# An expert layer whose first three query panels multiply x scaled by its channel gain, with the norm's token factor applied to the product

## The diff under test

In the last panels of the token mixer, ScalarE now also multiplies each finished block of x by its channel gain, into PSUM and, rounded, into a buffer, and VectorE takes its low part. Two more columns of this buffer hold the shift, so that a panel's product has 258 columns: 256 of the scaled x and the product of the shift. The first three query panels multiply this buffer; VectorE then multiplies the product by the token factor (`query_by_rstd`), and ScalarE adds the shift's product as a bias. The sums of squares and the spreading of the token factor stand between the products of the first panel, and the matmuls of zeros are gone there. The normalised x is made behind that, in pieces, through three PSUM banks; ScalarE's order is: three blocks, the first query, five blocks, the table load for Gelu, and then the round with the second query. The fourth panel (`first_normalised_panel`) is the first to use the normalised x.

```diff
...
+UNSCALED = 3
+TE = T + 2
+UNSCALED_AT = {2: (0, 1, 2), 3: (3,), 4: (4,), 5: (5,), 6: (6,), 7: (7,)}
...
-PAIRS_IN_ORDER = ("conv_in", "conv_out", "sel0", "mla_in", "mla_out", "sel1")
+PAIRS_IN_ORDER = ("conv_in", "conv_out", "mla_in", "mla_out")
...
+        shared_from = (nc.sbuf_base + 31) // 32 * 32
+        unscaled = [nc.alloc_sbuf_tensor_at(f"unscaled_x_{n}", [P, KB, TE], F32R, offset=shared_from + i * KB * TE * 4)
+                    for i, n in enumerate(("hi", "lo"))]
...
+        q_by_rstd = [arena[:, 2304 + i * T:2304 + (i + 1) * T] for i in range(UNSCALED)]
+        q_bias = [arena[:, 4096 + i:4097 + i] for i in range(UNSCALED)]
...
+        x_gain = ps[5:7]
+        x_norm = [ps[5 + k % 3][:, 0:T] for k in range(KB)]
...
+        gains_ready = sem("channel_gains_ready")
+        un_hi = sem("unscaled_hi_ready")
+        un_lo = sem("unscaled_lo_ready")
+        q_scaled = sem("queries_by_rstd_ready")
...
+            def first_normalised_panel(l, stage, j, nth, bank):
+                hi_slot, lo_slot, _, n = ring(stage, j)
+                count = KB * (2 * l + 1)
+                pe.wait_ge(pan_read[l], nth)
+                pe.wait_ge(hi_done, n)
+                block = lambda k: slice(k * P, (k + 1) * P)
+                for k in range(KB):
+                    pe.wait_ge(norm_hi, count + k + 1)
+                    pe.matmul(bank[:, 0:T], w_hi[:, hi_slot, block(k)], norm_act[0][k], start=(k == 0), stop=False)
+                pe.wait_ge(lo_done, n + RAW)
+                for k in range(KB):
+                    pe.matmul(bank[:, 0:T], w_lo[:, lo_slot, block(k)], norm_act[0][k], start=False, stop=False)
+                for k in range(KB):
+                    pe.wait_ge(norm_ready, count + k + 1)
+                    mm = pe.matmul(bank[:, 0:T], w_hi[:, hi_slot, block(k)], norm_act[1][k], start=False, stop=(k == KB - 1))
+                mm.then_inc(pan_done, 1)
             def wide_u_panel(l, stage, j, unroll, it, nth, bank):
...
             def peer(l):
-                busy(SC[0], 4)
-                block_square_sum(2 * l + 2)
-                busy(SC[0], 2)
-                spread_rstd(2 * l + 2)
-                busy(SC[0], 4)
-                pe.wait_ge(s_key, 16 * (l + 1))
+                def unscaled_products(i, w, x, blocks, last=False):
+                    weights, slot = (w_hi, w_lo)[w], ring(f"sel{l}", i)[w]
+                    for k in blocks:
+                        if i == 0:
+                            pe.wait_ge((un_hi, un_lo)[x], KB * l + k + 1)
+                        mm = pe.matmul(PAN[i % 2][:, 0:TE], weights[:, slot, k * P:(k + 1) * P], unscaled[x][:, k, :],
+                                       start=(w + x + k == 0), stop=(last and k == blocks[-1]))
+                    if last:
+                        mm.then_inc(pan_done, 1)
+                def unscaled_panel(i):
+                    n, early, late = ring(f"sel{l}", i)[3], range(KB - 2), range(KB - 2, KB)
+                    pe.wait_ge(hi_done, n)
+                    if i < 2:
+                        pe.wait_ge(evac[("conv_out", "mla_out")[l]], KB + i + 1)
+                    else:
+                        pe.wait_ge(pan_read[l], i + 1)
+                    if i == 0:
+                        unscaled_products(i, 0, 0, early)
+                        unscaled_products(i, 0, 1, early)
+                        block_square_sum(2 * l + 2)
+                        unscaled_products(i, 0, 0, late[:1])
+                        pe.wait_ge(lo_done, n + RAW)
+                        unscaled_products(i, 1, 0, early)
+                        spread_rstd(2 * l + 2)
+                        unscaled_products(i, 0, 1, late[:1])
+                        unscaled_products(i, 1, 0, late[:1])
+                        unscaled_products(i, 0, 0, late[1:])
+                        unscaled_products(i, 0, 1, late[1:])
+                        unscaled_products(i, 1, 0, late[1:], last=True)
+                    else:
+                        unscaled_products(i, 0, 0, range(KB))
+                        unscaled_products(i, 0, 1, range(KB))
+                        pe.wait_ge(lo_done, n + RAW)
+                        unscaled_products(i, 1, 0, range(KB), last=True)
                 def scores(i, h, p):
...
-                    if i == 0:
-                        first_pair(norm_hi, norm_ready, KB * (2 * l + 1), lambda p: wait_u(l, f"sel{l}", p, 0, 0, p + 1))
-                    if i > 1:
+                    if i < UNSCALED:
+                        unscaled_panel(i)
+                    elif i == UNSCALED:
+                        first_normalised_panel(l, f"sel{l}", i, i + 1, PAN[i % 2])
+                    else:
+                    if i == 1:
+                        pe.wait_ge(s_key, 16 * (l + 1))
...
-            def normalise(n, l, s0):
-                for k in range(KB):
+            def normalise(n, l, s0, blocks=range(KB), of=None):
+                for k in blocks:
-                    nc.scalar.activation(act_hi[:, k * T:(k + 1) * T], act32[:, k * T:(k + 1) * T],
+                    nc.scalar.activation(act_hi[:, k * T:(k + 1) * T], act32[:, k * T:(k + 1) * T] if of is None else of[k],
             def conv_high(k):
...
-            def residual_panels(stage, after):
+            def residual_panels(stage, after, l):
...
+                    for k in UNSCALED_AT.get(i, ()):
+                        scale = mod[:, l * 48 + 32 + k:l * 48 + 33 + k]
+                        if k == 0:
+                            act.wait_ge(gains_ready, l + 1)
+                            nc.scalar.copy(x_gain[0][:, T:T + KB], mod[:, l * 48 + 24:l * 48 + 32])
+                            nc.scalar.copy(unscaled[0][:, :, T:TE],
+                                           mod[:, l * 48 + 24:l * 48 + 32].unsqueeze(2).broadcast_to([P, KB, TE - T]))
+                        if k > 1:
+                            act.wait_ge(un_lo, KB * l + k - 1)
+                        nc.scalar.activation(x_gain[k % 2][:, 0:T], xT[:, k * T:(k + 1) * T], ACT.Copy, scale=scale)
+                        nc.scalar.activation(unscaled[0][:, k, 0:T], xT[:, k * T:(k + 1) * T], ACT.Copy, scale=scale
+                                             ).then_inc(un_hi, 1)
             def gelu(l, stage, j, unroll, it, bank, slot):
...
-                normalise(2 * l + 2, l, 3)
-                warm(ACT.Gelu)
+                    if i < UNSCALED:
+                        if i == 0:
+                            normalise(2 * l + 2, l, 3, range(3), x_norm)
+                        act.wait_ge(q_scaled, UNSCALED * l + i + 1)
+                        nc.scalar.activation(q_sb[:, n % 2, :], q_by_rstd[i], ACT.Identity, bias=q_bias[i]).then_inc(pan_read[l], 1)
+                        if i == 0:
+                            normalise(2 * l + 2, l, 3, range(3, KB), x_norm)
+                            warm(ACT.Gelu)
+                        continue
...
-            residual_panels("conv_out", "sel0")
+            residual_panels("conv_out", "sel0", 0)
...
-            residual_panels("mla_out", "sel1")
+            residual_panels("mla_out", "sel1", 1)
...
-            def scale_x(n, l, s0):
+            def scale_x(n, l, s0, blocks=range(KB), to=None):
-                for k in range(KB):
+                for k in blocks:
-                    dve.scalar_tensor_tensor(out=act32[:, c], in0=xT[:, c], scalar=gain[:, k:k + 1], in1=STAT[:, T:2 * T],
+                    dve.scalar_tensor_tensor(out=act32[:, c] if to is None else to[k], in0=xT[:, c], scalar=gain[:, k:k + 1], in1=STAT[:, T:2 * T],
-            def normalised_lo(n, l, s0):
+            def normalised_lo(n, l, s0, blocks=range(KB), of=None):
-                for k in range(KB):
+                for k in blocks:
-                    dve.scalar_tensor_tensor(out=act_lo[:, c], in0=act32[:, c], scalar=mod[:, sh + k:sh + k + 1],
+                    dve.scalar_tensor_tensor(out=act_lo[:, c], in0=act32[:, c] if of is None else of[k], scalar=mod[:, sh + k:sh + k + 1],
...
-                i.then_inc(sq_summed, 1)
+                        if j == KB - 2:
+                            i.then_inc(sq_summed, 1)
+                    for k in UNSCALED_AT.get(j, ()):
+                        dve.wait_ge(un_hi, KB * l + k + 1)
+                        if k == 0:
+                            sh = x_gain[0][:, T:T + KB].unsqueeze(2).broadcast_to([P, KB, TE - T])
+                            dve.tensor_tensor(unscaled[1][:, :, T:TE], sh, unscaled[0][:, :, T:TE].bitcast(F32), ALU.subtract)
+                        dve.tensor_tensor(unscaled[1][:, k, 0:T], x_gain[k % 2][:, 0:T], unscaled[0][:, k, 0:T].bitcast(F32),
+                                          ALU.subtract).then_inc(un_lo, 1)
...
+                    dve.sem_inc(gains_ready, 1)
...
             def peer(l):
+                def query_by_rstd(i):
+                    wait_product(f"sel{l}", i)
+                    dve.tensor_copy(q_bias[i], PAN[i % 2][:, T:T + 1])
```

(15 more changed lines are left out.)

## The program it belongs to

```python
def rms_norm(x, g):
    y = xf * lax.rsqrt(jnp.mean(xf * xf, axis=-1, keepdims=True) + NORM_EPS)
    return y * g
def modulate(x, g, shift, scale):
    return rms_norm(x, g) * (1 + scale) + shift
def peer_mixer(h, w_q, subkeys, u_tab, v_tab):
    q = (xc @ w_q).reshape(C, PEER_HEADS, 2, PEER_HALF)      # 16 query panels of 1024 x 128
    s = jnp.einsum("chpd,hpnd->chpn", q, subkeys)
    ...  # top 16 of each half, top 16 of their sums, softmax
    act = gelu(einsum(u_tab[expert], xc)) * g
    return jnp.einsum("chk,chkd->cd", act, v_tab[expert])
...
x = x + g1 * token_mixer(modulate(x, tok_norm[i], sh1, sc1))
x = x + g2 * peer_mixer(modulate(x, ch_norm[i], sh2, sc2), ...)
```

## The kernel as it stood

| | |
|---|---|
| time, median of 3 | 1874.1 us (1872.29 to 1877.06) |
| the profiled execution, its own time | 1872.34 us |
| its span | 1870.6 us |
| granted TensorE clock, mean | 0.994 |
| busy PE, DVE, ACT, POOL | 99%, 76%, 53%, 56% |
| chain that ended last, by engine | PE 93%, DMA 2%, DVE 2%, ACT 1%, issue 1%, POOL 1% |
| matmuls of zeros (line 631) | 111, of 0.39 us (median) |

### One profiled run, no edit

How to read it: one execution, slowest core, us unless ns; L and a number is a source line. 1 busy time by engine, 2 the same in 40 slices (tenths; PEclk the granted TensorE clock), 3 DMA queues, 4 the chain that set the end, 5 groups by cost and what they waited for, 6 DMA issues and landing times.

```text
span 1870.6 us, 37398 instructions
## 1 busy us (share of the span) xinstructions
PE 1854.6 (99%) x12427; PEld 1645.2 (88%) x12427; DVE 1427.7 (76%) x2818; ACT 998.2 (53%) x1578; POOL 1039.0 (56%) x508
## 2 busy tenths in 40 slices
PE   9999999999999999999999999999999999999998
PEld 8999999888888888887799999988888888888887
DVE  6757898899778977797764488977887688666866
ACT  4354555555555555554455645555555555555553
POOL 3877556766776776100063575677786777772000
PEclk8999999999999999999999999999999999999999
DMA  9987657889888988887633676567787778777764
GB/s 360 363 275 244 211 137 192 231 227 250 228 236 229 280 232 236 250 278 233 228 105 94 187 233 200 126 169 182 183 206 184 191 191 221 186 191 215 228 190 139
DMA packets 222024, 399.45 MB, mean 214 GB/s; under 512 B 84192, under 2 KB 131680, under 8 KB 221536
## 3 DMA queue, kind: packets, MB, share of 16 engines
q1 hardware_dynamic: 137856, 383.21, 63.7%
q0 software_dynamic: 55296, 0.22, 7.0%
q10 hardware_dynamic: 28768, 14.68, 2.8%
HBM read 382.11 MB, written 15.93 MB: 213 GB/s over the span
## 4 chain that ended last, share of the span: by engine, by line
PE 93%; DMA 2%; DVE 2%; ACT 1%; issue 1%; POOL 1%; DVEq 0%; SPq 0%; ACTq 0%; POOLq 0%
PE bank L686 36%; PE bank L671 18%; PE bank L676 9%; PE bank L650 6%; PE bank L655 6%; PE bank L651 6%; PE bank L717 1%; PE bank L705 1%; DMA raw<-in_panels 1%; PE bank L733 1%; DMA raw<-in_v_panels 1%; PE bank L530 1%; PE bank L510 1%; POOL w_lo L1391 1%; DVE w_lo L1452 1%
## 5 line engine op out<-in xcount | busy, mean ns | idle before, releaser
L1422 POOL DMA_INDIRECT gates_of_tile<-g_t,place x384 | 759.8, 1979 | 322.4 <-DMA gates_of_tile<-g_t,place 147.7
L1030 ACT CAST w_hi<-raw 128x1024 fp32r<-128x1024 f32 (+1 forms) x603 | 630.4, 1046 | 349.9 <-PE bank L686 100.5
L1452 DVE TENSOR_TENSOR w_lo<-raw,w_hi 128x1024 fp32r<-128x1024 f32 x488 | 597.2, 1224 | 233.1 <-PE bank L686 113.4
L671 PE MATMUL bank<-act_two,w_hi 128*128 128x512 f32 x1536 | 379.3, 389 | 0.0
L1391 POOL TENSOR_TENSOR w_lo<-raw,w_hi 128x1024 fp32r<-128x1024 f32 (+2 forms) x115 | 272.1, 2370 | 137.2 <-PE bank L531 56.0
L671 PEld LDWEIGHTS bank<-act_two,w_hi 128*128 128x128 f32 x1536 | 288.3, 188 | 59.8
L686 PE MATMUL bank<-w_hi,wt_hi 128*128 128x512 f32 x1024 | 324.4, 397 | 2.5 <-DVE wt_lo L1720 1.0
L686 PE MATMUL bank<-w_lo,wt_hi 128*128 128x512 f32 x1024 | 317.9, 391 | 0.0
L686 PE MATMUL bank<-w_hi,wt_lo 128*128 128x512 f32 x1024 | 317.0, 390 | 0.0
L650 PE MATMUL bank<-act_two,w_hi 128*128 128x256 f32 x984 | 246.3, 288 | 0.0
L651 PE MATMUL bank<-act_two,w_hi 128*128 128x256 f32 x984 | 241.2, 283 | 0.0
(11 more groups left out here) (264 smaller groups left out, 1884.7 us busy)
## 6 DMA issues: line engine op xcount, KB each, us to landing
raw<-in_u_panels SPq DMA_DIRECT2D x256, 512.0 KB, 3.8
raw<-in_v_panels SPq DMA_DIRECT2D x256, 512.0 KB, 3.6
raw<-in_panels SPq DMA_DIRECT2D x81, 512.0 KB, 4.9
ada<-in_ada_rows SPq DMA_DIRECT2D x56, 512.0 KB, 4.8
arena<-in_ada_rows SPq DMA_DIRECT2D x40, 512.0 KB, 7.0
gates_of_tile<-zero ACTq DMA_DIRECT2D x2, 4096.0 KB, 21.8
arena<-gates_of_tile SPq DMA_DIRECT2D x32, 256.0 KB
gates_of_tile<-g_t,place POOLq DMA_INDIRECT x384
```

Of the source, the lines that this page charges most:

```text
L671: pe.matmul(bank[:, 0:2 * T], w_hi[:, hi_slot, w], act_two[:, :, a], start=(k == 0), stop=False, skip_group_check=True)
L1030: nc.scalar.copy(w_hi[:, slot, 0:width], raw[:, slot, 0:width]).then_inc(hi_done, 1)
L1422: pool.indirect_dma_start(grid, bass.IndirectOffsetOnAxis(place[:, n:n + 1], 0), kept[:, n:n + 1], None, compute_op=ALU.add).then_inc(adde ...
L1452: dve.tensor_tensor(w_lo[:, lo_slot, 0:width], raw[:, slot, 0:width], w_hi[:, slot, 0:width].bitcast(F32), ALU.subtract).then_inc(lo_done, 1)
```

## Measured

The edit hardly moved the run time (+0.2%).

| | before | after |
|---|---|---|
| time, median | 1874.35 us (20 runs) | 1877.28 us (20 runs, 1874.44 to 1885.05) |
| ratio | | 1.002, 95% interval 1.0012 to 1.0027 |
| span of the profiled execution | 1870.6 us | 1875.3 us |
| granted clock, mean | 0.994 | 0.992 |
| PE's wait for the second query, longest | none | 4.0 us, at both seams |

The changed kernel is slower by 0.2%, 3.7 us by the ratio (2.2 to 5.1). A "seam" here is the stretch from the end of the output panels to the expert layer's third group of scores; there is one in each layer.

The account below looks back on a forecast made before the run. TensorE was taken to bound the kernel. Delays of 0.6 us at layer 0's seam, 0.5 for its stall, 0.6 at layer 1's seam and 1.5 for its late cast sum to 3.2 us slower: 1877.3 us, range 1867.5 to 1883.5.

Parts of the forecast that it names:

- the wait for the token factor: At both seams TensorE waits behind the token factor; 4.8 us a seam, 9.6 in all, could go.
- That ScalarE's order gives it back: At each seam the second query comes late: TensorE idle over 4 us, second scores at 142.5 us, 0.6 us later.
- The stall in the output panels of layer 0: In layer 0 ScalarE scales three blocks at once and the sum into x falls behind: 0.5 us added.
- The 1.5 us of layer 1: In layer 1 scaling activations queue behind ScalarE's cast, already 4.00 us late by DMA: about 1.5 us more.
- The clock: At each seam an idle TensorE may come back at half speed, costing 1 to 3 us, within the range.
- the forecast 3.2 us: Whole kernel: 0.6 + 0.5 + 0.6 + 1.5 = 3.2 us slower, 1877.3 us.
- The strongest way to the other side: Second query not held by the table load; about 4 us a seam kept, 1866.5 us; faster by over 0.3%: 0.17.

## Review

### Why the time was forecast rightly, and two of its parts were not

**The main cause of the outcome.** The seams are the two stretches, one a layer, from the end of the token mixer's output panels to the third group of scores, which stands behind the fourth query panel. The changed kernel took 1877.28 us beside 1874.35. The gain of the new products, some 4 us a seam, is spent whole on a wait of 4.0 us that TensorE has for the second query, ahead of the second scores, and the net loss is TensorE's clock, which is granted at half speed behind that wait. The stretch from the second scores to the third went from 3.44 to 5.71 us in layer 0 and from 3.59 to 5.79 in layer 1, at a granted clock of 0.55 and 0.54 for 1.00. With sixteen matmuls of zeros in the gap, and nothing else changed, the clock stayed at 1.00, the seams took 18.2 us for 20.4, and the ratio to the kernel before went from 1.0026 (1.0013 to 1.0038) to 1.0005 (0.9994 to 1.0017) on one chip. With the table load for Gelu moved behind the third query the wait shrank to 2.49 us and the ratio was 1.0001 (0.999 to 1.0011). With the second query written ahead of the eighth block as well, and ahead of the cast, the wait was gone and the ratio was 0.9976 (0.9965 to 0.9988).

**That the wait for the token factor could go: right.** It was put at 4.8 us a seam, between 127.34 and 132.12 us of layer 0 in the kernel before. In the changed kernel the products follow the output panels without a gap.

**That ScalarE's order gives it back: right, and nearly to the size.** The forecast was that TensorE would then stand for over 4 us, since ScalarE writes the second query only behind seventeen VectorE operations, the shift, the table load and a cast, with the second scores at 142.5 us of layer 0. Measured were 142.30 and a wait of 4.01 us; the last scaled block was there at 138.9 for a forecast 139.0. From the seam's start the scores are 0.09 us later than before, in layer 1 0.11; the forecast had 0.6 each. Counted from the seam's start, the scaling began as forecast (3.82 us for 3.86), the last scaled block came 0.4 us sooner (11.24 for 11.66), and from it to the scores it took 3.42 us for 3.5.

The table load took 1.28 us in the changed kernel, and the one-column activation behind it started 0.02 us after its end. The Trainium skill, ScalarE: Activation LUTs, What ACT_TABLE_LOAD costs, gives 1283 ns for the load and adds a drain of about 1380 ns to each switch of sets; by that, an estimate from the page's figure, the query would have come about 1.4 us later still. In this trace the load starts 0.02 us behind the last block as well, so no such pause stands on either side of it, and the measurement decides.

**The stall in the output panels of layer 0: right, 0.5 us forecast and measured.** ScalarE scales three blocks at once, VectorE's next sum into x comes late, and TensorE shows a wait of 0.25 us for it; that output panel takes 3.38 us for 2.89.

**The 1.5 us of layer 1: wrong.** It was taken from a cast that waited 4.00 us for its load, behind which the new activations were to queue. That wait was 0.67 us in the changed kernel, and 1.69 us in the one with zeros, and in both layer 1 takes 14.66 us from the seam's start to the second scores, like layer 0. Two things were wrong in it. A wait for a DMA seen once was carried over as a fixed quantity. And it was taken to reach the seam: in the kernel before, the 4.00 us wait ended at 1056.97, 3.5 us ahead of the seam, and the same stretch took 14.55 us there, for 14.57 in layer 0. What a wait of 4 us would do to the changed kernel no run shows.

**The clock: named, but left out of the sum.** The forecast gave 1 to 3 us a seam to a lower clock behind the idle time, as a possibility within the range. Measured were 2.27 and 2.20 us, and 2.7 and 1.3 in a second execution of the same kernel. So the forecast 3.2 us and the measured 3.7 agree for the wrong reason, and that they are so near is luck: delays of the chain were to cost 3.2 us and cost 0.7, and the clock was to cost nothing in the sum and cost 4 to 4.5. A forecast that puts over 4 us of idle time on an engine which the kernel before keeps busy with zeros should have had the clock in its likeliest case.

**The strongest way to the other side.** It was that the second query isn't held up, for 1866.5 us. It was not so in this kernel; once made so by ScalarE's order alone, the kernel took 1869.06 us beside 1873.35. The rest of that forecast went to the stall of 0.5 us and to a wait of 1.27 us a seam ahead of the third scores, for VectorE's search, which starts late.

### What to carry to other kernels

When work is moved ahead of a wait, follow the next thing that the engine will need, along the program order of the engine that makes it: here a table load, a cast and one block that had nothing to do with the query stood ahead of it, and took back all that was won. A gap was moved from where matmuls of zeros fill it to where none do, and it cost its length and then the clock, 4.0 us and some 2.2 a seam: count both, the second from a stretch at either clock. When the first wait is out of the way, look at once for the one behind it; it was 1.27 us away, on another engine.

### What the runs showed of the hardware

- The granted clock behind an idle stretch of TensorE was 0.50 to 0.67 each of four times after 4.0 us (two executions, two layers), lowered one time of two after 2.49 us (0.65 and 1.00, with the table load moved), and 1.00 behind the waits of 1.27 us in both layers of the kernel with the second query first. One lowering cost 2.2 to 2.7 us three times and 1.3 us once, in two executions of the same kernel. That the clock behind the same wait of 2.49 us can go either way was not expected.
- At the lower clock eight products of 256 columns, each with weights of its own, took 1.71 us from the first to the start of the next eight (145.02 to 146.73 us, changed kernel), at the full one 0.96 (145.86 to 146.82, with zeros in the gap): 0.214 and 0.120 us from one product to the next. The Trainium skill, TensorE: Matmul & The Clock Gate, Wait — 56ns, not 53.3ns?, has the spacing as columns over 1.2 GHz when cold, and columns over 2.4 GHz and about 2.5 ns when warm. For 256 columns that would be 213 and 109 ns, an estimate by that section; the trace agrees for the lower level, and is a tenth above it at the full one.
- Matmuls of zeros held the clock: behind sixteen of them, 3.82 us, the granted clock was 1.00 in both layers of two executions, for 0.50 to 0.67 without them.
- Between 940 and 1040 us, in the attention, every kernel had stretches of lowered clock, down to 0.81 over a window of 20 us, whose place and length changed from execution to execution. They explain much of the scatter between two executions of the kernel with zeros: from the first seam to the second it took 931.3 us in one and 937.9 in the other, and their spans are 1871.4 and 1877.0. Length times the missing share of the clock, summed over windows of 10 us, gives 3.4 us lost there in the one and 10.2 in the other, an estimate. Why the clock falls there was not tested.
